# First attention of a two-block transformer layer: whole float32 scores of two heads on the halves of the array, q and k laid out by residue, the modulation moved into the projection

## The diff under test

- q and k are kept whole in float32: one store and one load each instead of a high and a low part; on chip both heads of a pair lie in one tile, 64 partitions each. GpSimd copies them for patterns 4 and 16 into tiles laid out by residue, so no product reads with a stride.
- A unit's scores are two float32 products, one for each head, each over its own 64 partitions and into a PSUM bank of its own; before they were four products of rounded parts.
- Outputs and their transposes have one PSUM bank each instead of two, the last transpose comes one step earlier, and VectorE takes every third copy of the transposed probabilities instead of every fifth.
- The modulation goes along with the projection, in the chunks of columns without rotation; the convolution's tiles share memory with the rotation's.
- In Experts, VectorE forms the low parts of the first five pieces, after the search, instead of GpSimd during it.

```diff
...
@@ -304,6 +303,14 @@
                     self.z_free.append(("vg_out", i + 1))
         nr, nv, nconv = len(self.rot_at), len(self.vg_at), len(self.conv_at)
 
+        places = [(n, step) for n, (_, kind, c) in enumerate(self.order) if kind == "conv" or 3 <= c
+                  for step in range(self.HT) if n != len(self.chunks) - 1 and step % 4 != 3]
+        self.mod_at = {places[c]: c for c in range(Modulation.N)}
+        self.sum_at = {places[c + 2]: c for c in range(Modulation.N)}
+        self.sums_before = sum(1 for n, _ in self.sum_at if n < len(self.chunks) - 1)
+
         self.w_in = [s.dma(f"w_raw{i}_in", brought[i]) for i in range(4)]
         self.x_in = [s.dma(f"x{i}_in", NT // 2) for i in range(2)]
         self.small_in = s.dma("small_in", 6)
...
@@ -367,10 +374,16 @@
                 self.pe_to_hT(w, follow)
             if c < 3 and kind == "tokens" and step == self.HT - 1:
                 self.pe_qk(w, self.rot_at[n, step])
+            if (c := self.sum_at.get((n, step))) is not None:
+                w.wait_ge(self.h_out, NT if n < len(self.chunks) else 2 * NT)
+                w.wait_ge(self.mod.row_out, c - 1)
+                self.mod.pe_sum(w, c, self.xT_banks[c % 2])
 
     def pe_to_hT(self, w, t):
         w.wait_ge(self.core.eye_in, 1)
         w.wait_ge(self.xn_out, t + 1)
+        if t >= self.HT:
+            w.wait_ge(self.mod.row_out, self.sums_before)
         for h in range(2):
             i = 2 * t + h
             bank = self.xT_banks[i % 2]
...
@@ -569,20 +590,12 @@
                           self.sin[:, t, :, :].unsqueeze(1).broadcast_to([P, 8, 2, HD // 2]),
                           ALU.mult).then_inc(self.rotated.h, 1)
 
-    def dve_qk(self, w, r, c):
-        out, bank = self.qkT[r % 2], self.qk_banks[r % 2]
-        bv = bank[:, :].rearrange("p (k t) -> p k t", k=4)
-        w.wait_ge(self.qk_hi, r + 1)
-        for k0, k1, scale in self.qk_scales(c):
-            end = w.e.scalar_tensor_tensor(out.lo[:, k0:k1, :], bv[:, k0:k1, :], scale,
-                                           out.hi[:, k0:k1, :].bitcast(F32), ALU.mult, ALU.subtract)
-        end.then_inc(self.qk_lo.h, 1)
-
-    def dve_conv(self, w, z, i, j):
+    def dve_conv(self, w, z, i, j, rotations):
 
         e, u, acc, done = w.e, self.u, self.acc, self.conv_dve
         bank = lambda part: self.z_banks[(z + part) % 4]
         w.wait_ge(self.z_out, z + 2)
+        w.wait_ge(self.rope_out, rotations)
         w.wait_ge(self.conv_act, 2 * i + 1)
         w.wait_ge(done, 7 * i)
         e.tensor_tensor(u[:, j, 2:BANK + 2], bank(1)[:, :], self.cc[:, :], ALU.mult).then_inc(done.h, 1)
...
@@ -683,10 +701,9 @@
                 w.e.dma_start(to[:, :, part * P:(part + 1) * P], self.wv[:, k:k + self.PK, lo:lo + P]).then_inc(done.h, 16)
 
     def sp_qk(self, w, r, c, t):
-        w.wait_ge(self.qk_lo, r + 1)
-        for half, tile in enumerate((self.qkT[r % 2].hi, self.qkT[r % 2].lo)):
-            w.e.dma_start(self.core.s_qkT[half, 4 * c:4 * c + 4, :, t * P:(t + 1) * P].rearrange("k p t -> p k t"),
-                          tile[:, :, :].bitcast(F32)).then_inc(self.qk_st[r % 2].h, 16)
+        w.wait_ge(self.qk_out, r + 1)
+        w.e.dma_start(self.core.s_qkT[4 * c:4 * c + 4, :, t * P:(t + 1) * P].rearrange("k p t -> p k t"),
+                      self.qkT[r % 2][:, :, :]).then_inc(self.qk_st[r % 2].h, 16)
 
     def sp_vg(self, w, i, c, t):
         rows = slice(t * P, (t + 1) * P)
...
@@ -756,7 +773,7 @@
         wb, done, k = self.wa[n % 2], self.added, (1 + self.SUMS) * n
         w.wait_ge(self.c_act, 1)
         w.wait_ge(self.w_in[n % 2], n // 2 * 2 + 2)
-        w.wait_ge(self.summed, n)
+        w.wait_ge(self.summed, n - 2)
         w.e.tensor_tensor(wb[:, :, :], wb[:, :, :], self.ca[:, :].unsqueeze(2).broadcast_to([P, ND, ADA_CHUNK]),
                           ALU.mult).then_inc(done.h, 1)
         half = ND // 2
...
@@ -835,12 +854,9 @@
         s = core.signals
         self.stack, sb = core.scope()
         self.band = sb("band", [P, 2 * P])
-        self.slots = []
-        for i in range(2):
-            self.slots.append(dict(
-                q_hi=[sb(f"at_qhi{i}{h}", [P, S], F32R) for h in range(2)],
-                q_lo=[sb(f"at_qlo{i}{h}", [P, S], F32R) for h in range(2)],
-                k=[sb(f"at_k{i}{h}", [P, S], F32R) for h in range(2)]))
+        pair = lambda name: (sb(name + "_q", [P, S]), sb(name + "_k", [P, S]))
+        self.plain = [pair(f"at{i}") for i in range(2)]
+        self.dilated = {n: pair(f"at_by{PATTERNS[n][1]}") for n in range(1, NP3)}
         self.values = [sb(f"at_v{i}", [P, NT, P]) for i in range(3)]
         self.scores = [sb(f"scores{i}", [P, 2, 2 * P]) for i in range(2)]
         self.probs = [sb(f"probs{i}", [P, 2, 2 * P]) for i in range(4)]
@@ -848,8 +864,8 @@
         self.oT = [sb(f"oT{i}", [P, P]) for i in range(3)]
         self.rows = [sb(f"rows{i}", [P, ROW]) for i in range(self.NROWS)]
         banks = core.banks
-        self.s_banks, self.t_banks, self.o_banks, self.b_banks = banks[0:2], banks[2:4], banks[4:6], banks[6:8]
-        self.mod = Modulation(core, sb, self.b_banks)
+        self.s_banks = [(banks[0], banks[1]), (banks[2], banks[3])]
+        self.t_banks, self.o_bank, self.r_bank = banks[4:6], banks[6], banks[7]
 
         self.units = []
         for hp in range(NHP):
...
@@ -907,41 +908,32 @@
 
 
     def pe(self, w):
-        w.wait_ge(self.cleared, 4)
         N = len(self.units)
         for i in range(self.steps()):
-            if 0 <= i - 7 < N:
-                self.pe_rows(w, i - 7)
+            if 0 <= i - 6 < N:
+                self.pe_rows(w, i - 6)
+            if 0 <= i - 3 < N:
+                self.pe_turn(w, i - 3)
             if 0 <= i - 5 < N:
                 self.pe_value(w, i - 5)
-            if 0 <= i - 3 < N:
-                self.pe_turn(w, i - 3)
             if i < N:
                 self.pe_score(w, i)
-            if (c := self.mod_chunk(i)) is not None:
-                self.mod.pe_sum(w, c, self.pe_b_bank(w, self.b_use["mod", c]))
-
-    def pe_b_bank(self, w, i):
-        if i >= 2:
-            kind, n = self.b_free[i - 2]
-            w.wait_ge(self.row_out if kind == "row" else self.mod.row_out, n)
-        return self.b_banks[i % 2]
 
     def pe_score(self, w, u):
         hp, n, d, r, b = self.units[u]
-        s, lo, bank = self.slots[hp % 2], self.lo(u), self.s_banks[u % 2]
-        at = r + d * P * b
-        qs = slice(at, at + d * (P - 1) + 1, d)
-        k0 = at - d * (P - lo)
-        ks = slice(k0, k0 + d * (2 * P - lo - 1) + 1, d)
+        lo, banks = self.lo(u), self.s_banks[u % 2]
+        q, k = self.dilated[n] if n else self.plain[hp % 2]
+        at = r * (S // d) + b * P
         w.wait_ge(self.maxed, u - 1)
-        w.wait_ge(self.qk_in[hp % 2][0], 7 * (hp // 2 + 1))
-        if hp == 0 and (d > 1 or b >= NT // 2):
-            w.wait_ge(self.qk_in[0][1], 7)
+        if n:
+            w.wait_ge(self.by_residue, 4 * hp + 2 * n)
+        else:
+            w.wait_ge(self.qk_in[hp % 2][0], 2 * (hp // 2 + 1))
+            if hp == 0 and b >= NT // 2:
+                w.wait_ge(self.qk_in[0][1], 2)
         for h in range(2):
-            out = bank[:, h * 2 * P + lo:(h + 1) * 2 * P]
-            w.e.matmul(out, s["q_hi"][h][:, qs], s["k"][h][:, ks], start=True, stop=False)
-            end = w.e.matmul(out, s["q_lo"][h][:, qs], s["k"][h][:, ks], start=False, stop=True)
+            own = slice(h * HD, (h + 1) * HD)
+            end = w.e.matmul(banks[h][:, lo:2 * P], q[own, at:at + P], k[own, at - P + lo:at + P], start=True, stop=True)
         end.then_inc(self.scored.h, 1)
 
     def pe_turn(self, w, u):
@@ -958,27 +950,26 @@
 
     def pe_value(self, w, u):
         hp, n, d, r, b = self.units[u]
-        bank, pT, v, kb0 = self.o_banks[u % 2], self.probsT[u % 3], self.values[n], self.lo(u) // P
+        pT, v, kb0 = self.probsT[u % 3], self.values[n], self.lo(u) // P
         by, copies = self.copy_at[u]
-        w.wait_ge(self.oT_out, u - 1)
+        w.wait_ge(self.oT_out, u)
         w.wait_ge(self.copied[by], copies)
         w.wait_ge(self.v_in[n], self.v_in[n].count // NHP * (hp + 1))
         for h in range(2):
+            own = slice(h * HD, (h + 1) * HD)
             for kb in range(kb0, 2):
                 blk = r * (NT // d) + b - (1 - kb)
-                end = w.e.matmul(bank[h * HD:(h + 1) * HD, 0:P], v[:, blk, h * HD:(h + 1) * HD], pT[:, h, kb, :],
-                                 start=kb == kb0, stop=kb == 1)
+                end = w.e.matmul(self.o_bank[own, 0:P], v[:, blk, own], pT[:, h, kb, :], start=kb == kb0, stop=kb == 1)
         end.then_inc(self.valued.h, 1)
 
     def pe_rows(self, w, u):
-        bank = self.pe_b_bank(w, self.b_use["row", u])
+        w.wait_ge(self.row_out, u)
         w.wait_ge(self.oT_out, u + 1)
-        w.e.transpose(bank[:, 0:P], self.oT[u % 3][:, :], self.core.eye[:, :]).then_inc(self.o_turned.h, 1)
```

(164 more changed lines are left out.)

47 lines of the change are left out of this document (21 added, 26 removed).

## The program it belongs to

```python
SEQ, D_MODEL, HEAD_DIM, N_ATTN_HEADS = 2048, 1024, 64, 12
DILATED_PATTERNS = ((128, 1), (512, 4), (2048, 16))      # (window, dilation)

def first_block(x, ...):
    h = rmsnorm(x, norm_pre_g)
    z = jnp.einsum('bsd,de->bse', h, w_in)
    q, k, v, g_attn, c_h, c_b, c_c, g_conv = jnp.split(z, cuts, axis=-1)
    q, k = rope(q, pos), rope(k, pos)                       # 12 heads of 64
    for window, dilation in DILATED_PATTERNS:
        # positions regrouped by residue mod dilation, then a causal band of 128 keys back
        o_i, lse_i = dilated_window_attn(q, k, v, window, dilation)
    o = sum over the patterns of softmax(lses) * o_i
    ...                                                     # gate, causal conv, w_out, norm, residual

def second_block(x, c, ...):
    mod = jnp.einsum('bd,de->be', silu(c), w_ada) + b_ada   # 1024 x 6144, used only here
    ...                                                     # Fourier mixing, windowed attention
    x = x + g2 * expert_choice_moe(...)                     # 16 experts, 256 tokens each
```

## The kernel as it stood

| | |
|---|---|
| time, median of 3 runs | 4012.17 us (4011.32 to 4013.86) |
| the profiled execution | 4005.56 us, span 4003.8 us, mean granted clock 0.936 |
| TensorE matmuls busy | 3514.3 us (88%) |
| VectorE, ScalarE, GpSimd busy | 1861.8, 1358.0, 1007.5 us |
| DMA | 559.78 MB, mean 140 GB/s |

### One profiled run, no edit

The page is one execution under the profiler, slowest core; times in us unless marked ns, Lnnn a source line. Parts: engine busy times, 40 slices in busy tenths (PEclk is TensorE's granted clock), DMA queues, the critical chain, the costliest instruction groups (busy, mean ns, idle before and its releaser), DMA issues. The chain is left out here.

```text
span 4003.8 us, 56440 instructions
## 1 busy us (share of the span) xinstructions
PE 3514.3 (88%) x21711; PEld 2951.7 (74%) x21711; DVE 1861.8 (47%) x4393; ACT 1358.0 (34%) x2957; POOL 1007.5 (25%) x1112
## 2 busy tenths in 40 slices
PE   6999999958799996869977598994599999999998
PEld 4788778846677774759954265873599999999997
DVE  3421342034455567852211198224656555555553
ACT  4112311135456562124410155122133333333342
POOL 3100310023333333324410142344112122121221
PEclk9999999979899998989988699996799999999999
DMA  5422441176566636623251454224166666666663
GB/s 162 125 66 92 121 126 61 66 147 173 137 152 158 158 84 242 205 93 93 83 168 20 76 90 83 95 100 139 68 208 213 207 210 211 209 212 207 214 204 112
DMA packets 514530, 559.78 MB, mean 140 GB/s; under 512 B 55252, under 2 KB 437044, under 8 KB 510294
## 3 DMA queue, kind: packets, MB, share of 16 engines
q1 hardware_dynamic: 447782, 475.07, 38.0%
q0 software_dynamic: 60352, 79.78, 10.0%
q10 hardware_dynamic: 6128, 1.32, 0.2%
HBM read 436.90 MB, written 119.10 MB: 139 GB/s over the span
## 5 line engine op out<-in xcount | busy, mean ns | idle before, releaser
L994 ACT ACTIVATE probs<-scores,rows 128x256 f32<-128x256 f32 (+1 forms) x576 | 261.3, 454 | 246.3 <-DVE rows L1037 245.5
L1037 DVE CUSTOM_DVE_ANT_0 scores<-bank,band 128x256 f32<-128x256 f32 (+1 forms) x576 | 187.7, 364 | 297.8 <-PE bank L944 214.4
L172 PE MATMUL bank<-w_hi,hT_hi 128*128 128x512 f32 x768 | 309.0, 402 | 0.9 <-POOL hT_lo L631 0.9
L943 PE MATMUL bank<-at_k,at_qhi 128*128 128x256 f32 (+1 forms) x576 | 233.2, 412 | 82.2 <-DVE rows L1037 47.6
L173 PE MATMUL bank<-w_lo,hT_hi 128*128 128x512 f32 x768 | 304.8, 397 | 0.0
L174 PE MATMUL bank<-w_hi,hT_lo 128*128 128x512 f32 x768 | 304.7, 397 | 0.0
L943 PEld LDWEIGHTS bank<-at_k,at_qhi 128*128 128x128 f32 x576 | 158.4, 275 | 84.4 <-DVE rows L1037 49.3
L2628 ACT ACTIVATE e_sil<-bank 128x256 f32<-128x256 f32 x128 | 49.1, 383 | 489.7 <-PE bank L174 489.6
L944 PE MATMUL bank<-at_k,at_qlo 128*128 128x256 f32 (+1 forms) x576 | 207.9, 368 | 0.0
L760 POOL TENSOR_TENSOR w_ada<-w_ada,c_act 128x1024 f32<-128x1024 f32 x48 | 90.9, 1895 | 420.6 <-DMA b_ada<-in_b_ada 237.9
L2670 DVE TENSOR_TENSOR e_hid<-e_sil,bank 128x256 f32<-128x256 f32 x128 | 53.4, 417 | 270.2 <-ACT e_sil L2628 270.2
(11 more groups left out here) (356 smaller groups left out, 10805.5 us busy)
## 6 DMA issues: line engine op xcount, KB each, us to landing
e_raw<-in_w_gate SPq DMA_DIRECT2D x64, 1024.0 KB, 5.2
e_raw<-in_w_up SPq DMA_DIRECT2D x64, 1024.0 KB, 5.7
e_raw<-in_w_down SPq DMA_DIRECT2D x64, 1024.0 KB, 5.3
w_raw<-in_w_in SPq DMA_DIRECT2D x48, 512.0 KB, 3.8
w_ada<-in_w_ada SPq DMA_DIRECT2D x48, 512.0 KB
s_o<-rows SPq DMA_DIRECT2D x288, 66.0 KB, 3.6
o_in<-s_o SPq DMA_DIRECT2D x48, 396.0 KB, 4.3
s_qkT<-qkT_hi SPq DMA_DIRECT2D x48, 256.0 KB, 2.3
```

The costliest lines, as they stand in the source:

```text
L172: pe.matmul(out, left.hi, right.hi, start=start, stop=False)
L943: w.e.matmul(out, s["q_hi"][h][:, qs], s["k"][h][:, ks], start=True, stop=False)
L994: end = w.e.activation(pr[:, h, lo:], sc[:, h, lo:], ACT.Exp, bias=row[:, P + h:P + h + 1], scale=-1.0, accum_out=row[:, P + 2 + h:P + 3 + h])
L1037: end = w.e.tensor_tensor_reduce(sc[:, h, lo:], bank[:, h * 2 * P + lo:(h + 1) * 2 * P], self.band[:, lo:], 1.0, 3e38, ALU.add, ALU.min, r ...
```

## A guess before measuring

TensorE was taken to set the pace in first attention, busy 581 of 652 us. Attention 150 us less, start 20 less, projection 5 more, Experts 5 less: 170 us less, 3842 us, between 3780 and 3920.

## Timing with the edit

Change in run time: -1.5%.

The changed kernel takes 3953.2 us (median of 4 runs, 3951.21 to 3954.71) against 4011.74 us before: a ratio of 0.9854, 95% interval 0.9837 to 0.9871. It is 58.5 us faster, where 170 us were forecast, and lies outside the range of 3780 to 3920 us.

What follows compares the result with a forecast made beforehand.

Steps and rivals of the forecast that it cites:

- The projection: Projection stage: it takes the modulation in and drops the low parts of q and k, 5 us more.
- Attention: First attention: cheaper scores, modulation gone, fewer loads and some 40 of 71 us TensorE idle time gone, 150 us less.
- The scores: Score products in first attention: 0.5 us less for each of 192 strided units, nothing for 96 others, 96 us.
- Scores on the two halves of the rows run side by side: First attention: assumed concurrent like value products on column halves; about 0.6 us for a unit of 256 keys.
- The start of attention: Loads before first attention: 2 MB instead of 5, 20 us less.
- Experts: Search in Experts: five blocked steps go, some 20 us, but later low parts delay loads; 5 us less.
- The way to the other side: Row-half scores run in succession, TensorE's clock falls, GpSimd delays rotation and expert start: 4030 us; slower 0.04.

## Afterwards

### Why the prediction had the direction right and the size wrong

The change made the kernel 58.5 us faster; 170 us were forecast. The main cause is one term of the sum, the projection. It was put at 5 us more for taking in the modulation, and it became 123.4 us longer, almost as much as attention gained.

**The projection (forecast +5 us, measured +123.4 us): the step that failed.** The forecast put 5 us in all on taking in the modulation and dropping the low parts of q and k. It did not ask when each chunk would be ready at its new place. A chunk of w_ada is loaded, multiplied and added up by GpSimd, and summed by TensorE over the partitions in a small product, called a sum here. The change puts three sums in succession behind each group of products of the convolution, with no other work for TensorE between them. Two chunks wait in two buffers. The third is loaded only when the first one's row is out, and then passes GpSimd: in one case the load was issued at 251.58 us, GpSimd ran from 256.18 to 260.7 us, and TensorE stood for 12.43 us. Seven such waits of 10.8 to 12.4 us make 82.2 of the 85.0 us that TensorE waited for GpSimd's chunks. Two remedies confirm it, each with all the work left in. With the sums set apart, other products of TensorE between them, the waits were 12.2 us and the kernel took 3877.7 us; with a third buffer they were 17.4 us and it took 3874.7 us. The latter is 78.5 us under the changed kernel, so that much of the gain was lost in the two-buffer chain.

What is left of the 123.4 us has two parts. Each sum costs TensorE 0.51 us in the midst of rounded products (0.98 against 0.47 us from start to start), by estimate 24.5 us for 48. And behind each of the seven long waits TensorE ran at half clock (1.2 GHz, a granted clock of 0.50) for 5 to 6 us more, where the wider spacing of its products lost 18 us in all. Both are read from the trace and not isolated by a run; with the waits they make 127.5 us, 4 more than measured. The other edits of the projection cost nothing and gave almost nothing back: with the modulation put back beside attention, and the dropped low parts and the tiles shared with the convolution left as changed, it ended at 816.7 us against 817.8 before the change.

**Attention (forecast -150 us, measured -142.6 us): right in sum.** The forecast had 96 us from the scores, 15 us from the modulation's sums, and 40 of the 71 us in which TensorE idled, for fewer loads and less other work. With the modulation moved and the old score path kept (its loads spaced as before) attention took 622.0 us, against 652.0 before and 509.4 with the change. So 30 us came with the modulation's leaving, 15 of them TensorE's busy time, as forecast. The other 113 us came with the score path: 78 us of busy time, and 34 us of idle time. In all, 49 us of idle time went, against the 40 forecast. The score path loads 2 MB instead of 5 for a pair, and VectorE's waits for the stores of its rows belong to it: 70.6 us before, 69.7 us with only the modulation moved, none with the new scores, whether the modulation was beside them or not.

Nor are the two independent. With the new scores and the modulation left beside them attention took 685.0 us, more than before. Five times GpSimd's copies by residue (3.98 and 3.92 us in one case) delayed a chunk, TensorE waited 5.6 us for it and then ran at half clock for 41 to 46 us; in all the clock stood at half for some 270 of 685 us. The modulation had to leave for the new score path to pay.

**The scores (forecast 96 us, some 70 us in the rows): too high, and the gain lies in the stride.** The forecast gave 0.5 us to each of the 192 units that read with a stride and nothing to the 96 others. Read from start to start at full clock, the old four products took 1.11 us over 256 keys with a stride of 4, 0.92 us over 128 keys with a stride of 16, and 0.56 us over 256 keys without a stride. The new two take mostly 0.64 and 0.56 us over 256 and 128 keys, whatever the pattern. By these figures 72 units gain 0.47 us, 120 units 0.36 us, and the 96 others lose 0.08 us each, 69 us in all. So on TensorE the gain comes from q and k laid out by residue. The old rounded products took less time than the whole ones where nothing was strided, and on the new layout they might do as well or better; no run tried that. What the whole products bring is one part of q and k to store and load instead of two.

**Scores on the two halves of the rows run side by side: right.** Two whole float32 products over 256 keys left four records that took mostly 0.64 us to the next instruction and over 128 keys 0.56 us; the forecast had 0.6 and 0.4. One after the other the former would need more: elsewhere in the kernel before, 16 records of whole-array float32 products over 512 columns ran from 2146.38 to 2153.34 us, 0.435 us each, so four over 256 columns would take about 0.87 us by estimate. Over 128 keys the same estimate is 0.44 us, so there it decides nothing. The Trainium skill, TensorE: Matmul & The Clock Gate, section "Part 3: Packing small matmuls — row/col tiling", says that matmuls on different row groups of the array run concurrently; the trace agrees with its 0.64 us over 256 keys.

**The start of attention (forecast -20 us, measured -24.3 us): right.** 2 MB are loaded instead of 5, and the pause fell from 35.6 to 11.3 us.

**Experts (forecast -5 us, measured -12.8 us): right in kind, small in size.** With the low parts of the first five pieces alone given back to GpSimd, as before the change, the kernel took 12.3 us more. Five steps of VectorE's search took 21.5 us beside GpSimd's low parts and 1.8 us without. That the loads would wait for the later low parts was right too: the chain of the changed kernel has a load of 8.78 us behind the second of them. But the forecast put some 15 us on this, and of the 19.7 us to be had 12 to 13 came. The Trainium skill, SBUF — State Buffer, section "SBUF: two separate sides", says that VectorE and GpSimd share a pair of ports by an exclusive lock, held for the whole instruction, where VectorE's operation has two inputs in SBUF and GpSimd's reads SBUF. The trace agrees: a comparison of two tiles that takes 0.97 us lasts 5.28 us beside a GpSimd instruction of 4.50 us, while the count behind it, which reads one tile, keeps its 0.96 us beside the next one of 5.21 us.

The way to the other side that the forecast named, with scores in succession and rotation delayed by GpSimd, did not happen. It named GpSimd's long work as a risk and looked for it at the rotation, where TensorE's waits stayed as they were (14.3 us before, 14.2 us after), and not at the sums themselves.

### What to carry to other kernels

When work moves to another stage, walk through its buffers at the new place: which one is free when, what load and what engine stand between two uses, and whether the engine that consumes has work of its own between them. A stage that is bound by TensorE took in the small foreign products about equally well in two ways: one at a time between long ones (3877.7 us), or three in succession with three buffers (3874.7 us). With three in succession and two buffers it took 3953.2 us. The price is their start-to-start cost there plus every wait that the buffers leave open.

When a change alters the form of a product and its layout at once, price them apart: here the rows without a stride show that the old form of the products was the faster one. And a helper engine's work also spaces what it issues: taking 209 us of GpSimd's work out of attention, with the old score path kept, bunched the loads and cost 87 us, until a wait put the spacing back.

### What the runs showed of the hardware

- The time at half clock after a wait of TensorE differs widely. In the projection a wait of 12.43 us went with 13.65 us at half clock, 8 of them within the wait. In attention with the modulation beside the new scores a wait of 5.63 us was followed by 43 us at 0.50 in which TensorE was busy for 41.48 us; five waits of that length all had such a stretch behind them. Why the second lasts so much longer these runs don't tell.
- Score products of rounded float32 parts over 256 columns, four in a row, take 0.56 us from start to start when they read q and k without a stride and 1.11 us when they read them with a stride of 4, at the full clock both times. Over 128 columns with a stride of 16 four take 0.92 us.
- A float32 product of 128 columns with a single output row, set between rounded products of 512 columns, adds 0.51 us from start to start, more than two of the rounded ones take (0.47 us).
- GpSimd's tensor copy of 128x2048 float32 values with a stride of 4 or 16 elements takes 3.65 to 3.99 us, and VectorE's reads of PSUM beside it kept their time: during two such copies (3.95 and 3.99 us, from 1017.42 us of the changed kernel on) they took 0.28 to 0.29 us over 128 columns, where their mean in the kernel before was 0.29 us.
